# A two-block transformer kernel on one core: a reordered prologue, and the front of each layer's first head one chunk sooner

## The edit

The first chunk of weights is loaded and split in two halves of 256 KB, with semaphores of their own, and TensorE starts on the first half. x comes in eight loads of one tile, tiles 0 to 2 on ScalarE's queue and 3 to 7 on SyncE's, between and behind the weights; the small constants follow them. ScalarE takes tiles of h, squares and the splits of the weights in turn. The bounds, the angles and the sines stand behind the splits of h; the sines come after `rstd`. The angles and the mask have buffers of their own, and the s_x counter becomes one semaphore for each tile. GpSimd clears a tile, and TensorE runs four matmuls on it whose result nobody reads, before its first weights. The sums of squares are taken by TensorE two steps before the end of the second chunk instead of behind it. In both layers, the front of head 0 is issued one chunk sooner on ScalarE and VectorE, and the first decays (`begin(0)`) come before `first(3, 1)` and the last split.

```diff
@@ -218,7 +218,8 @@
         rstd = tmp("rstd", 18)
         lnt = tmp("lnt", 19)
         stg = [tmp(f"stg{i}", 20 + i) for i in range(4)]
-        mask_in = tmp("mask_in", 24, 2)
+        mask_in = tmp("mask_in", 8, 2)
+        angle = [tmp(f"angle{i}", 10 + i) for i in range(4)]
         squared = [tmp(f"squared{i}", 20 + i) for i in range(KT)]
         mu, mu_sq = tmp("mu", 28), tmp("mu_sq", 29)
...
@@ -493,11 +502,26 @@
         @block.sync
         def _(eng):
-            eng.dma_start(epsc[:], a_c1[:, 384:389]).then_inc(s_first, 16)
+            h0 = CHUNK // 2 * P
+            eng.dma_start(raw[:, 0, 0:h0], a_wts[0][:, 0:h0]).then_inc(s_half, 16)
             eng.dma_start(par1[:], a_par1).then_inc(s_first, 16)
-            eng.dma_start(sq[0][:].bitcast(I32), a_pos.partition_broadcast(P)).then_inc(s_first, 16)
-            eng.dma_start(x[:], a_x).then_inc(s_x, 16)
-            with eng.Fori(0, DEPTH * (CH1 + CH2) // 2 + 1) as pair:
+            eng.dma_start(raw[:, 0, h0:], a_wts[0][:, h0:]).then_inc(s_raw[0], 16)
+            eng.dma_start(x[:, 3, :], a_x[:, 3, :]).then_inc(s_x[3], 16)
+            eng.dma_start(raw[:, 1, :], a_wts[1]).then_inc(s_raw[1], 16)
+            for k in range(4, KT):
+                eng.dma_start(x[:, k, :], a_x[:, k, :]).then_inc(s_x[k], 16)
+            eng.dma_start(epsc[:], a_c1[:, 384:389]).then_inc(s_eps, 16)
+            eng.dma_start(ones[:], a_c1[:, 128:256]).then_inc(s_ones, 16)
+            eng.dma_start(sq[0][:].bitcast(I32), a_pos.partition_broadcast(P)).then_inc(s_pos, 16)
+            eng.dma_start(swap1[:], a_c1[:, 256:384]).then_inc(s_ident, 16)
+            eng.dma_start(ident[:], a_c1[:, 0:128]).then_inc(s_ident, 16)
+            for s in range(2):
+                eng.wait_ge(s_wlo, 2 + s + 1)
+                eng.dma_start(raw[:, s, :], a_wts[2 + s]).then_inc(s_raw[s], 16)
+            eng.dma_start(scanm[:], a_c1[:, 389:901]).then_inc(s_const, 16)
+            eng.dma_start(mask_in[:, 0:len(LEVELS) * P], a_m1).then_inc(s_const, 16)
+            eng.dma_start(par2[:], a_par2).then_inc(s_const, 16)
+            with eng.Fori(2, DEPTH * (CH1 + CH2) // 2 + 1) as pair:
                 for s in range(2):
                     src = a_wts[bass.ds(eng.snap(pair * 2 + s), 1)].rearrange("a p n -> p (a n)")
                     eng.wait_ge(s_wlo, pair * 2 + s + 1)
@@ -511,12 +535,8 @@
         @block.scalar
         def _(eng):
             act = eng.activation
-            eng.dma_start(ident[:], a_c1[:, 0:128]).then_inc(s_const, 16)
-            eng.dma_start(ones[:], a_c1[:, 128:256]).then_inc(s_const, 16)
-            eng.dma_start(swap1[:], a_c1[:, 256:384]).then_inc(s_const, 16)
-            eng.dma_start(scanm[:], a_c1[:, 389:901]).then_inc(s_const, 16)
-            eng.dma_start(mask_in[:, 0:len(LEVELS) * P], a_m1).then_inc(s_const, 16)
-            eng.dma_start(par2[:], a_par2).then_inc(s_const, 16)
+            for k in range(3):
+                eng.dma_start(x[:, k, :], a_x[:, k, :]).then_inc(s_x[k], 16)
             def split_hi(pair, s):
                 eng.wait_ge(s_raw[s], (pair + 1) * 16)
@@ -593,31 +613,44 @@
                     turn(j)
                 eng.preload_act_table_set("natural_log_exp_and_others")
-            eng.wait_ge(s_first, 48)
-
-            eng.wait_ge(s_pre, 1)
-            act(small[:, 16:32], small[:, 0:16], ACT.Exp).then_inc(s_sin, 1)
-            split_hi(0, 0)
-            split_hi(0, 1)
-
-            eng.wait_ge(s_pre, 2)
-            act(sin1[:], stg[2][:], ACT.Sin)
-            act(cos1[:], stg[3][:], ACT.Sin).then_inc(s_sin, 1)
+            def first_high(k):
+                eng.wait_ge(s_x[k], 16)
+                act(h_hi[:, k, :], x[:, k, :], ACT.Copy, scale=par(par1, 0, C_AN + k)).then_inc(s_hhi, 1)
             eng.preload_act_table_set("natural_log_exp_and_others")
-            eng.wait_ge(s_x, 16)
             for L in range(DEPTH):
                 p_proj, p_ab, p_wo, p_gu, p_down = layer1(L)
                 if L == 0:
-                    for k in range(KT):
-                        h_hi_of(0, k, k, lambda k: par(par1, 0, C_AN + k))
-                    for k in range(KT):
-                        square(s_xr, k + 1, k, k)
+                    half_k = CHUNK // 2
+                    eng.wait_ge(s_half, 16)
+                    act(w_hi[:, 0, 0:half_k].rearrange("p a b -> p (a b)"), raw[:, 0, 0:half_k * P],
+                        ACT.Copy).then_inc(s_halfh, 1)
+                    eng.wait_ge(s_first, 16)
+                    first_high(0)
+                    eng.wait_ge(s_raw[0], 16)
+                    eng.wait_ge(s_used, 1)
+                    act(w_hi[:, 0, half_k:].rearrange("p a b -> p (a b)"), raw[:, 0, half_k * P:],
+                        ACT.Copy).then_inc(s_whi, 1)
+                    first_high(1)
+                    square(s_x[0], 16, 0, 0)
+                    first_high(2)
+                    square(s_x[1], 16, 1, 1)
+                    first_high(3)
+                    square(s_x[2], 16, 2, 2)
+                    split_hi(0, 1)
+                    first_high(4)
+                    first_high(5)
+                    square(s_x[3], 16, 3, 3)
+                    first_high(6)
+                    first_high(7)
+                    for k in range(4, KT):
+                        square(s_x[k], 16, k, k)
+                    eng.wait_ge(s_pre, 1)
+                    act(small[:, 16:32], small[:, 0:16], ACT.Exp).then_inc(s_sin, 1)
+                    eng.wait_ge(s_eps, 16)
                 statistics(2 * L, p_proj)
-
-                eng.wait_ge(s_lamp, L + 1)
-                act(small[:, 36:38], ps[6][:, 0:2], ACT.Exp).then_inc(s_lame, 1)
                 def front_exp(h):
                     hh = L * HEADS + h
@@ -657,17 +690,24 @@
                     eng.wait_ge(g_ot, hh + 1)
                     act(row(ob_hi, h), ob[:], ACT.Copy).then_inc(g_ohi, 1)
+                if L == 0:
+                    eng.wait_ge(s_pre, 2)
+                    act(sin1[:], angle[2][:], ACT.Sin)
+                    act(cos1[:], angle[3][:], ACT.Sin).then_inc(s_sin, 1)
+                    eng.preload_act_table_set("natural_log_exp_and_others")
+                front_exp(0)
+                eng.wait_ge(s_lamp, L + 1)
+                act(small[:, 36:38], ps[6][:, 0:2], ACT.Exp).then_inc(s_lame, 1)
                 split_hi(p_proj + 2, 0)
+                front_logs(0)
                 split_hi(p_proj + 2, 1)
-                front_exp(0)
+                front_k(0)
                 split_hi(p_proj + 3, 0)
-                front_logs(0)
                 split_hi(p_proj + 3, 1)
-                front_k(0)
                 split_hi(p_proj + 4, 0)
-                split_hi(p_proj + 4, 1)
                 decays(0, 0)
                 decays(0, 1)
+                split_hi(p_proj + 4, 1)
                 for h in range(HEADS):
                     hh = L * HEADS + h
@@ -855,7 +895,7 @@
                     elif j == 5 and to_matmul:
                         split_chunk(c0 + KT + 3)
-            eng.wait_ge(s_const, 96)
+            eng.wait_ge(s_const, 48)
             for L in range(DEPTH):
                 act(gb[:, L, :, 0:16], cube(par2[:, L, 0:48], 16), ACT.Copy).then_inc(s_gh, 1)
...
@@ -978,6 +1018,7 @@
                 add_squares(n).then_inc(s_sqp, 1)
+            eng.memset(sT[:], 0.0).then_inc(s_warm, 1)
             for L in range(DEPTH):
@@ -988,6 +1029,7 @@
                     eng.tensor_tensor(qr[:], row(M, T_Q + h), cos1[:], ALU.mult)
                     eng.tensor_tensor(kr[:], row(M, T_K + h), cos1[:], ALU.mult).then_inc(s_rc, 1)
+                eng.wait_ge(s_sin, 2)
                 cosines(0)
                 for h in range(HEADS):
                     hh = L * HEADS + h
@@ -1067,6 +1109,7 @@
             tt, ts, stt = eng.tensor_tensor, eng.tensor_scalar, eng.scalar_tensor_tensor
             for s in (s_wlo, s_used, s_bank, s_pair, s_ab):
                 eng.sem_inc(s, 2)
+            eng.sem_inc(s_xr, 8)
             def split_lo(pair, s):
                 eng.wait_ge(s_whi, pair * 2 + s + 1)
...
+            def bounds():
+                tt(small[:, 16:24], par1[:, 0, C_LBF:C_LBF + 8], par1[:, 1, C_LBF:C_LBF + 8], ALU.max)
...
+            def bounds_out():
...
+            def turns():
+                eng.wait_ge(s_pos, 16)
+                eng.wait_ge(s_eps, 16)
...
+            def angles():
...
             for L in range(DEPTH):
                 p_proj, p_ab, p_wo, p_gu, p_down = layer1(L)
+                if L == 0:
+                    half_k = CHUNK // 2
+                    eng.wait_ge(s_halfh, 1)
+                    tt(w_lo[:, 0, 0:half_k].rearrange("p a b -> p (a b)"), raw[:, 0, 0:half_k * P],
+                       w_hi[:, 0, 0:half_k].rearrange("p a b -> p (a b)").bitcast(F32), ALU.subtract).then_inc(s_halfl, 1)
+                    eng.wait_ge(s_first, 16)
+                    h_lo_of(0, 0, 0, lambda k: par(par1, 0, C_AN + k))
```

(141 more changed lines are left out.)

## What the kernel has to compute

```python
def first_block(x, positions, w_in, ...):            # x: 1 x 512 x 1024, float32; DEPTH = 2
    cos, sin = rope_tables(positions)
    lbs = hgrn_lower_bounds(hg_lb_logits)            # softmax over the layers, cumulated
    for layer in range(DEPTH):
        h = rmsnorm(x, attn_norm[layer])
        proj = h @ w_in[layer]                       # 1024 x 6144
        y_a = diff_attention(a_q, a_k, a_v, cos, sin, da_lambda[layer], ...) @ w_a[layer]
        y_b = hgrn2_bidirectional(b_q, b_ff, b_fb, b_i, b_g, lbs[0, layer], lbs[1, layer], ...) @ w_b[layer]
        merged = jax.nn.sigmoid(gate_a) * y_a + jax.nn.sigmoid(gate_b) * y_b
        x = x + merged @ w_o[layer]
        h = rmsnorm(x, ffn_norm[layer])
        x = x + (jax.nn.silu(h @ w_gate[layer]) * (h @ w_up[layer])) @ w_down[layer]
    return rmsnorm(x, final_norm)

def reference(...):
    return second_block(first_block(...), ...)       # two more layers of feed-forward, mixer, feed-forward
```

## The kernel as it stood

| | us |
|---|---|
| median of 3 runs | 3589.61 (3588.12 to 3590.41) |
| the profiled execution's own time | 3584.19 |
| its span in the profile | 3582.4 |
| TensorE (PE) matmuls busy | 3506.2 (98%) |
| VectorE (DVE) busy | 1934.6 (54%) |
| ScalarE (ACT) busy | 1386.9 (39%) |
| GpSimd (POOL) busy | 468.7 (13%) |
| mean granted clock of TensorE | 0.998 |

### One profiled run, no edit

The page is one execution under the profiler, slowest core; times in us unless marked ns, Lnnn a source line. Parts: engine busy times, 40 slices in busy tenths (PEclk is TensorE's granted clock), DMA queues, the critical chain, the costliest instruction groups (busy, mean ns, idle before and its releaser), DMA issues.

```text
span 3582.4 us, 44557 instructions
## 1 busy us (share of the span) xinstructions
PE 3506.2 (98%) x16012; PEld 2810.9 (78%) x16012; DVE 1934.6 (54%) x2485; ACT 1386.9 (39%) x1950; POOL 468.7 (13%) x320
## 2 busy tenths in 40 slices
PE   7999999999999999999999999999999999999998
PEld 5777788888777788888888866788878887678886
DVE  6888544433888654433444487633263327873334
ACT  4455443323445443322333255432243224653223
POOL 2333110001333210001200110200020003020002
PEclk9999999999999999999999999999999999999999
DMA  3111222223111232222322211222222222122222
GB/s 109 65 61 63 100 94 94 100 94 118 65 59 65 73 111 97 96 96 98 106 97 96 94 65 56 88 98 94 99 84 98 94 99 83 54 71 94 100 94 100
DMA packets 87378, 315.42 MB, mean 88 GB/s; under 512 B 9952, under 2 KB 10592, under 8 KB 86880
## 3 DMA queue, kind: packets, MB, share of 16 engines
q1 hardware_dynamic: 84384, 305.48, 25.1%
q10 hardware_dynamic: 2880, 8.39, 0.7%
HBM read 309.64 MB, written 4.19 MB: 88 GB/s over the span
## 4 chain that ended last, share of the span: by engine, by line
PE 89%; DVE 6%; DVEq 2%; ACT 1%; issue 1%; DMA 1%; POOLq 0%; SPq 0%; ACTq 0%; POOL 0%
PE ps L1760 22%; PE ps L1762 21%; PE ps L1761 21%; PE sc L1760 5%; PE sc L1761 5%; PE sc L1762 5%; DVE w_lo L1073 2%; PE ps L1928 2%; DVE h_lo L1520 1%; PE sc L1915 1%; PE ps L1853 1%; PE sc L2001 1%; DVEq L1378 1%; DVEq L1544 1%; DVE stg L1359 1%
## 5 line engine op out<-in xcount | busy, mean ns | idle before, releaser
L1073 DVE TENSOR_TENSOR w_lo<-raw,w_hi 128x1024 fp32r<-128x1024 f32 x574 | 733.8, 1278 | 1117.7 <-ACT w_hi L524 1117.4
L524 ACT ACTIVATE w_hi<-raw 128x1024 fp32r<-128x1024 f32 x574 | 608.8, 1061 | 1442.3 <-PE ps L1762 771.0
L1760 PE MATMUL ps<-h_hi,w_hi 128*128 128x512 f32 x2576 | 1049.8, 408 | 23.3 <-DVE h_lo L1083 23.1
L1762 PE MATMUL ps<-h_hi,w_lo 128*128 128x512 f32 x2576 | 1005.6, 390 | 0.0
L1761 PE MATMUL ps<-h_lo,w_hi 128*128 128x512 f32 x2576 | 1004.8, 390 | 0.0
L1760 PEld LDWEIGHTS ps<-h_hi,w_hi 128*128 128x128 f32 x2576 | 484.5, 188 | 150.7 <-issue 62.9
L1762 PEld LDWEIGHTS ps<-h_hi,w_lo 128*128 128x128 f32 x2576 | 484.0, 188 | 103.9
L1761 PEld LDWEIGHTS ps<-h_lo,w_hi 128*128 128x128 f32 x2576 | 485.2, 188 | 97.0 <-issue 9.1
L1760 PE MATMUL ps<-hid_hi,w_hi 128*128 (+1 forms) x792 | 309.7, 391 | 0.0
L1762 PE MATMUL ps<-hid_hi,w_lo 128*128 (+1 forms) x792 | 308.2, 389 | 0.0
L1761 PE MATMUL ps<-hid_lo,w_hi 128*128 (+1 forms) x792 | 308.2, 389 | 0.0
(11 more groups left out here) (314 smaller groups left out, 4345.7 us busy)
## 6 DMA issues: line engine op xcount, KB each, us to landing
raw<-wts SPq DMA_DIRECT2D x574, 512.0 KB, 3.2
x<-xT SPq DMA_DIRECT2D x1, 2048.0 KB, 10.5
x<-xT ACTq DMA_DIRECT2D x1, 2048.0 KB, 8.8
parked<-x ACTq DMA_DIRECT2D x8, 256.0 KB, 2.0
x<-parked ACTq DMA_DIRECT2D x1, 2048.0 KB, 8.1
outT<-x SPq DMA_DIRECT2D x8, 256.0 KB, 2.1
mask_in<-m ACTq DMA_DIRECT2D x1, 448.0 KB, 12.6
moves<-c ACTq DMA_DIRECT2D x1, 320.0 KB, 3.2
```

Source lines behind the costliest of these rows:

```text
L524: act(w_hi[:, s].rearrange("p a b -> p (a b)"), raw[:, s, :], ACT.Copy).then_inc(s_whi, 1)
L1073: tt(w_lo[:, s].rearrange("p a b -> p (a b)"), raw[:, s, :], w_hi[:, s].rearrange("p a b -> p (a b)").bitcast(F32), ALU.subtract).then_inc ...
L1760: mm(out, w_hi[:, s, b, :], hi, start=start, stop=False, skip_group_check=True)
L1762: return mm(out, w_lo[:, s, b, :], hi, start=False, stop=stop, skip_group_check=True)
```

## On the chip

Change in run time: -0.45%.

The changed kernel takes 3573.14 us (median of 5 runs, 3570.65 to 3574.43) against 3589.58 (5 runs, 3588.12 to 3590.41): a ratio of 0.9955, interval 0.9941 to 0.9968. It is 16.4 us faster, where 19.1 were forecast, and inside the range. Later runs of the kernel before, beside the experiments, spread from 3582.2 to 3590.0 with medians of 3587.96 and 3587.39 (15 runs each); against these the gain is 14 to 15 us.

What follows compares the result with a forecast made beforehand. The prediction took late weights and x to hold up TensorE's start, with ScalarE setting the pace after the change. Prologue and front gave 3589.6 - 16.8 - 3.0 = 3569.8, stated as 3570.5 us, range 3566 to 3576.

Steps and rivals of the forecast that it cites:

- main term: Prologue: the third chunk of projection starts near 22.2 us instead of 39.04, 16.8 us less.
- TensorE waits 23.1 us because weights and x come late, and behind the prologue it is busy: Prologue: TensorE waits 23.1 us for the first low part of h; time taken off its start stays off the end.
- ScalarE sets the pace, and its last high part is ready near 13.3 us: New prologue: from about 4 us, two weight chunks (2 x 1.06), eight high parts (5.0), four squares (2.1) end near 13.3.
- the last low part follows at 14, and the first chunk ends near 15: New prologue: VectorE's last low part of h ends near 14 us, TensorE's first chunk near 15.
- the 22.2 forecast: Start of the third chunk of projection in us, claimed against 39.04 before.
- The forecast's own terms, 15, 5.4 and 2.0: Prologue, in us: first chunk ends near 15, second 5.4 later, sums of squares cost 2.0 as before.
- the four matmuls on a cleared tile: TensorE before its first weights: matmuls only to warm the engine give little, since h paces the first chunk; no size given.
- the wait of 1.23 us for GpSimd goes: Sums of squares in the prologue: they cost 2.0 us as before, without the 1.23 us of waiting for GpSimd.
- angles and sines move into idle time, and nothing is counted for them: Behind the third chunk's start: angle arithmetic (some 5 us) and sines fall into VectorE's and ScalarE's idle time, counted as nothing.
- the front of the first head gives 3.0 us: First head of each layer: the earlier front removes two TensorE waits of 1.5 us for the first X, 3.0 in all.

## Afterwards

### Why the prediction was right in its direction and half wrong in its main term

**What caused the gain.** Two parts, the new prologue above all. It gets weights, x and the high and low parts of h (rounded on ScalarE, the remainder on VectorE) to TensorE sooner, and starts the third chunk of projection at 30.37 us instead of 39.04: 8.7 us, of which 7.2 are the first chunk's earlier end (23.0 instead of 30.2) and 1.2 a wait for GpSimd's sum that is gone. With the first head's front in its old order and the prologue alone new, the kernel took 3579.43 us against 3587.96, 8.5 us less (interval about 4 to 12). The front alone, on the old prologue, gave 3.6 us (3583.75 against 3587.39), for two waits of TensorE of 1.5 us each that it removes; the interval of this part runs from nothing to 6 us. Together 12.1 us, close to the 11.3 us between the two profiled spans.

**Step: TensorE waits 23.1 us because weights and x come late, and behind the prologue it is busy.** Right. The first useful matmul moved from 23.13 to 7.14, and the time taken off in front stayed off the end.

**Step: ScalarE sets the pace, and its last high part is ready near 13.3 us.** Some 2 us early. It ended at 15.6: ScalarE stood idle for 1.45 and then 1.50 us, waiting for the two halves of the first weights. It never waited for an x tile.

**Step: the last low part follows at 14, and the first chunk ends near 15.** This step failed: 22.1 and 23.0. The low parts of h on VectorE were priced at the 0.67 us between two of them in the old prologue, where GpSimd was idle. The change makes each square early, between the splits, so GpSimd's six additions of squares now start at 10.8 instead of 27.8 and run through VectorE's last low parts. The two then alternate, one instruction each: the last low parts start at 15.35, 17.03, 18.72 and 20.40, GpSimd's additions in between at 16.70, 18.39 and 20.07. An addition alone lasts 1.28 us and a low part alone 0.75. So the addition that starts at 18.39 would be over near 19.67, and the low part that starts at 18.72 ends at 20.48, 0.8 us behind that: it seems to do its work only when the addition is over. With five of the six additions left out and nothing else changed, each low part took 0.75 us, the last ended at 16.6, the third chunk started at 26.5 and the kernel took 3567.59 us, 5.5 less than with them; the third chunk alone came 3.9 us sooner, of the 8.2 that the forecast missed, and the rest of the 5.5 lies within the spread of the runs. The loads were the same there, so they are not the cause. The Trainium skill, SBUF — State Buffer, section Who interferes with whom, has the rule: a VectorE instruction with two inputs in SBUF contends with a GpSimd instruction that reads SBUF, and the port pair that the two engines share is an exclusive lock. The trace agrees: a low part reads x and the high part, both in SBUF, and it lasts 1.7 us beside an addition and 0.75 without.

**The rest of the miss is ScalarE's later end and TensorE's clock.** Without the slow low parts the third chunk still started at 26.5 instead of the 22.2 forecast. Of these 4.3 us, 2.6 come from the last low part, over at 16.6 instead of 14, and 1.5 from the time between it and the end of the first chunk, 2.5 us instead of 1.0. (The forecast's own terms, 15, 5.4 and 2.0, add up to 22.4 and not 22.2, which changes nothing.) Waiting 3.64 us for a low part, TensorE falls to a granted clock of 0.50 (1.2 GHz) until about 22. In the changed kernel this is hidden, since the chunk is paced by low parts of 1.7 us; with five additions gone it was not, and it took back 1.6 us of the 5.5 by which the last low part came sooner. This does not happen every time: with the additions held back, TensorE's waits in the first chunk were alike, the clock stayed at 1.00 to its end, and the first chunk ended 1.0 us behind the last low part. The forecast's step that the four matmuls on a cleared tile, which run ahead of the first weights, give little was right: without them the kernel took 3571.62 us and the third chunk started at 29.97. They are over at 6.8 us, well before the wait of 3.64 us.

**Step: the wait of 1.23 us for GpSimd goes.** Right by itself: the sum of squares found the additions done. But the price was paid elsewhere. Holding the same additions back until the last low part gave low parts of 0.75 us, then a wait of 3.56 us for the sum and the lower clock behind it, the third chunk at 31.6 us, and 3573.18 us in all, no gain. So in this order of TensorE's work the additions cost about the same in either place.

**Step: angles and sines move into idle time, and nothing is counted for them.** Right. The sines ended at 34.0 us, and from its first useful matmul to 70 us TensorE waited for low parts of h and for nothing else.

**Step: the front of the first head gives 3.0 us.** A little low by the rows, and open by the times. The front gave 3.6 us alone on the old prologue, and taking it out of the changed kernel cost 6.3 (3579.43 against 3573.14), with medians that each carry a spread of some us. In the profile of the changed kernel the second layer's first head wait starts at 938.30 against 947.58, and the last one of the first layer at 358.77 against 366.07: 2.0 us of further gain there, where 1.5 were counted. In the first layer it is 2.3 by the rows with and without the front on the new prologue, 4.3 in all, and 1.3 on the old prologue.

**Why the total came so close all the same.** In part by luck. The prologue gave 8 us less than forecast, and the time came out only 2.6 us above it. Part of the difference is the kernel before: its runs spread from 3582.2 to 3590.0, with a mean granted clock of 0.998 in those of up to 3584.2 and of 0.996 or 0.997 in those above it. The forecast started from 3589.6, its profiled execution took 3584.19. What differs between profiles is where short stretches of lower clock fall, most of them behind TensorE's eight softmax waits of 2.5 us in the heads. Before, then after, each from one such wait to the next long piece of the chain (start, duration):

```profile
110.68 2.38 DVE stg L1359
130.62 3.43 PE sc L2001 x8
```

```profile
100.28 2.37 DVE stg L1430
121.81 3.43 PE sc L2090 x8
```

The same work takes 19.9 us in the first and 21.5 in the second, where the granted clock between 104 and 108 was 0.58: one such stretch costs 1.6 us. The profiled execution of the kernel before has none behind its eight waits and two late in the kernel (2210 and 3146), that of the changed kernel three behind its waits (104, 190 and 941). So single spans differ by a few us for this alone.

The count closes the account between these two profiles: 8.7 us for the third chunk, 2.3 and 2.0 for the front in the two layers, less 1.6 for one stretch more, make 11.4, and the spans differ by 11.3. It also explains why the experiments' profiles do not order as their rows in the prologue do. With the new prologue and the old front there are five such stretches between 70 and 3500 us, which is 3.2 of the 6.7 us by which its span is longer than that of the changed kernel. With five additions left out there are five as well, and its span is only 0.5 us shorter, though its third chunk starts 3.9 sooner. With the additions held back there is one, and its span is 1.5 shorter, though its third chunk starts 1.3 later. That such stretches make up the 5.4 us between the profiled execution of the kernel before and its first median is argued from the mean clocks, not shown. What decides which wait is followed by one stays open.

### What to carry to other kernels

Before work is moved forward to fill an idle engine, look at which instructions of the others it will now run beside: here squares that were ready sooner set GpSimd's additions against VectorE's two-input instructions, which took 1.7 us instead of 0.75, on the path that the change was meant to shorten. Price an instruction by rows in which the neighbour is busy as it will be. Where effects of a few us are compared, count the stretches of lower granted clock in both profiles first: here one costs 1.6 us, and the profiles had between one and five.

### What the runs showed of the hardware that was not expected

A small instruction pays the whole of the neighbour's: a VectorE operation on 128x8 elements took 1.25 us while GpSimd added, and 0.16 us when the additions were left out. With the additions held back, operations on the angles with a single SBUF tensor as input (128x512, float32) were hit too, 1.36 to 1.41 us instead of 0.43 to 0.49:

```profile
17.35 1.41 DVE L1217 TENSOR_SCALAR angle<-sq,epsc 128x512 f32<-128x512 f32 x1
18.83 1.36 DVE L1220 TENSOR_SCALAR angle<-angle 128x512 f32<-128x512 f32 x1
```

Waits of TensorE of only 2.4 us were followed by the lower clock in none to three of eight cases per profiled execution, at 1.5 to 1.6 us each.
